# Pooling per tile of 128 tokens in the output projection, in place of pieces of 512 during latent projection

**Profile.** The page is one execution under the profiler, slowest core; times in us unless marked ns, Lnnn a source line. Parts: engine busy times, 40 slices in busy tenths (PEclk is TensorE's granted clock), DMA queues, the critical chain, the costliest instruction groups (busy, mean ns, idle before and its releaser), DMA issues. The chain is left out here.

```text
span 3884.8 us, 54537 instructions
## 1 busy us (share of the span) xinstructions
PE 3566.5 (92%) x19090; PEld 3095.3 (80%) x19090; DVE 2028.4 (52%) x3177; ACT 1882.6 (48%) x3261; POOL 1272.9 (33%) x1006
## 2 busy tenths in 40 slices
PE   8999798998999999979983899999999999999993
PEld 6999676666777777757762899999999999999992
DVE  3332345777888888832227544444444444444443
ACT  4333223886888888843330343443443443433433
POOL 1111045886888888942221000000000000000000
PEclk9999898998999999989995899999999999999996
DMA  7444699531222222035641445545544445445447
GB/s 244 157 157 90 208 379 330 109 69 26 50 50 44 45 44 50 6 112 179 181 149 44 152 141 162 156 146 162 151 150 138 144 151 161 152 150 162 148 122 276
DMA packets 368694, 539.12 MB, mean 139 GB/s; under 512 B 39618, under 2 KB 257010, under 8 KB 365566
## 3 DMA queue, kind: packets, MB, share of 16 engines
q1 hardware_dynamic: 340356, 448.80, 37.5%
q0 software_dynamic: 13824, 50.34, 5.4%
q10 hardware_dynamic: 14336, 37.77, 2.5%
HBM read 394.27 MB, written 142.48 MB: 138 GB/s over the span
## 5 line engine op out<-in xcount | busy, mean ns | idle before, releaser
L1531 POOL TENSOR_TENSOR att_pr<-att_e,att_pr 128x512 fp32r<-128x512 f32 x640 | 816.5, 1300 | 170.5 <-ACT att_pr L1384 161.4
L2246 POOL DMA_INDIRECT s_x<-moe_ye,moe_to_add x48 | 92.9, 1935 | 1438.1 <-DVE moe_ye L2467 1429.0
L1449 DVE TENSOR_REDUCE att_mx<-att_m_ps 128x1 f32<-128x512 f32 x640 | 423.2, 682 | 77.0 <-PE att_m_ps L1262 68.7
L2405 DVE TENSOR_TENSOR keep_wl<-keep_raw,keep_wh 128x1024 fp32r<-128x1024 f32 x380 | 440.0, 1221 | 33.6 <-ACT keep_wh L2335 33.5
L2335 ACT ACTIVATE keep_wh<-keep_raw 128x1024 fp32r<-128x1024 f32 x380 | 369.9, 1045 | 123.0 <-PE moe_d_ps L2312 123.0
L1378 ACT ACTIVATE att_e<-att_s_ps 128x512 f32<-128x512 f32 x640 | 379.0, 592 | 75.3 <-PE att_s_ps L1289 42.1
L1384 ACT ACTIVATE att_pr<-att_e 128x512 fp32r<-128x512 f32 x640 | 402.9, 630 | 17.9 <-issue 2.6
L1471 DVE TENSOR_TENSOR att_acc_ps<-att_acc_ps,att_e 128x512 f32<-128x512 f32 x544 | 374.7, 689 | 12.9 <-ACT att_e L1378 6.7
L2362 ACT ACTIVATE moe_silu<-moe_a_ps 128x384 f32<-128x384 f32 x128 | 63.0, 492 | 652.4 <-PE moe_u_ps L2285 652.4
L2443 DVE TENSOR_TENSOR moe_hf<-moe_u_ps,moe_silu 128x384 f32<-128x384 f32 x128 | 71.4, 558 | 543.6 <-ACT moe_silu L2362 543.5
L2283 PE MATMUL moe_a_ps<-moe_xh,keep_wh 128*128 128x384 f32 x1024 | 345.5, 337 | 2.1 <-DVE moe_xl L2413 2.1
(11 more groups left out here) (284 smaller groups left out, 7722.9 us busy)
## 6 DMA issues: line engine op xcount, KB each, us to landing
keep_raw<-w_gate SPq DMA_DIRECT2D x64, 1024.0 KB, 5.1
keep_raw<-w_up SPq DMA_DIRECT2D x64, 1024.0 KB, 7.6
keep_raw<-w_down SPq DMA_DIRECT2D x64, 1024.0 KB, 6.3
inp_raw<-w_ada SPq DMA_DIRECT2D x48, 512.0 KB, 6.0
s_ct<-inp_ct SPq DMA_DIRECT2D x24, 640.0 KB, 3.1
prj_ct<-s_ct SPq DMA_DIRECT2D x6, 2560.0 KB, 12.4
s_kn<-prj_out SPq DMA_DIRECT2D x24, 512.0 KB, 9.4
s_qn<-prj_out SPq DMA_DIRECT2D x24, 512.0 KB, 9.3
```

What stands on the lines that cost most here:

```text
L1449: nc.vector.tensor_reduce(mx[:, u % CB, u // CB:u // CB + 1], m_ps[u % MB][:, :], AX, ALU.max).then_inc(max_part, 1)
L1531: nc.gpsimd.tensor_tensor(pr[:, s % RING, 1, :], e[:, s % RING, :], pr[:, s % RING, 0, :].bitcast(F32), ALU.subtract).then_inc(lo_done, 1)
L2405: nc.vector.tensor_tensor(wl[:, s, part, :], raw[:, s, part, :], wh[:, s, part, :].bitcast(F32), ALU.subtract).then_inc(w_lo_done, 1)
```

**Starting point.**

| what | value |
|---|---|
| median of three runs | 3889.8 us |
| the profiled execution | 3886.55 us, span 3884.8 us |
| busy in the span: TensorE, VectorE, ScalarE, GpSimd | 92%, 52%, 48%, 33% |
| moved by DMA | 539.12 MB |
| latent projection, 500 to 540 us: TensorE / VectorE / GpSimd busy | 40.00 / 20.29 / 13.98 us |
| same stretch: DMA share, rate | 1.03, 400 GB/s |
| output projection, 1850 to 1900 us: TensorE / VectorE / GpSimd busy | 48.39 / 12.49 / 14.63 us |
| same stretch: DMA share, rate | 0.58, 178 GB/s |

**Reference program.**

```python
for g, w in enumerate((2, 4, 8, 16)):
    lo = jnp.clip(t - w // 2, 0, s)
    hi = jnp.clip(t + (w - w // 2), 0, s)
    means.append((cs_g[:, hi] - cs_g[:, lo]) / (hi - lo))   # cs: running sum over tokens
d = mean - ug                                               # ug: the 512 columns u
y = einsum('bsgc,gcd->bsgd', d, w_pool) * pool_scale
x = x + g1 * (concat([att, y], -1) @ w_out)
```

**Patch.** The pooling jobs leave latent projection, with their fetches, stores and buffers; `s_diff` is gone. `s_ut` gets 8 zero columns at both ends of each group of tokens, written in the input projection. In output projection SyncE loads, for each tile, 144 columns of `s_ut` (128 and 8 on either side) for all four channel groups as the last of the tile's loads, and VectorE makes sums, mean and difference for all of them in nine instructions, with a table of inverse counts (`inverse`, loaded at the stage's start). ScalarE's split waits for them. The loop over blocks is unrolled for the first group of tokens.

```diff
 # latent projection: removed
-            for n, (g, c, o) in enumerate(JOBS):          # GpSimd
...
-            def fetch(n):                                 # SyncE
...
-            def store_diff(n):
...
-            def difference(n):                            # VectorE
...
 # output projection, SyncE
-                    sp.dma_start(mix[:, u, KA:KD], w["s_diff"][:, :, bass.ds(r * 2 * P + u * P, P)]
-                                 .rearrange("c p t -> p c t")).then_inc(mix_in[u], 16)
+                    if before is not None:
+                        sp.wait_ge(diff_done, 2 * r - (1 - u))
+                    at = r * 2 * P + u * P + 2 * HALO * g
+                    sp.dma_start(ut[:, u], w["s_ut"][:, :, bass.ds(at, SPAN)].rearrange("c p t -> p c t")
+                                 ).then_inc(ut_in[u], 16)
 # ScalarE
             def mix_high(r, u, first):
                 act.wait_ge(att_scaled, 2 * r + u + 1)
+                act.wait_ge(diff_done, 2 * r + u + 1)
 # VectorE
+            def pool(r, u):
+                n = 2 * r + u
...
+                dve.wait_ge(ut_in[u], 16 * r + 16)
+                if not isinstance(n, int) or n:
+                    dve.wait_ge(diff_done, n)
+                src = ut[:, u]
+                for level in range(KA):
+                    reach = 1 << level >> 1
+                    lo, hi = 2 * reach + (level == 0), SPAN - 2 * reach + (level > 0)
+                    back, ahead = (reach, reach) if level else (1, 0)
+                    nc.vector.tensor_tensor(total[:, level], src[:, 0, HALO - back:HALO + P - back],
+                                            src[:, 0, HALO + ahead:HALO + P + ahead], ALU.add).then_inc(total_done, 1)
+                    if level < KA - 1:
+                        dst = sums[level]
+                        nc.vector.tensor_tensor(dst[:, :, lo:hi], src[:, 1:, lo - back:hi - back],
+                                                src[:, 1:, lo + ahead:hi + ahead], ALU.add).then_inc(level_done[level], 1)
+                        dve.wait_ge(level_done[level], n + 1)
+                        src = dst
+                dve.wait_ge(total_done, KA * n + KA)
+                nc.vector.tensor_tensor(total[:], total[:], inverse[:, edge], ALU.mult).then_inc(mean_done, 1)
+                dve.wait_ge(mean_done, n + 1)
+                nc.vector.tensor_tensor(mix[:, u, KA:KD], total[:], ut[:, u, :, HALO:HALO + P],
+                                        ALU.subtract).then_inc(diff_done, 1)
             def body(r, g, before, last=False):
+                if not last:
+                    pool(r + 1, 0)
                 mix_low(r, 1, before is None)
...
                     nc.vector.tensor_scalar(xn[:, u, :], x1[:, u, :], ms[:, u:u + 1], None,
                                             ALU.mult).then_inc(xn_done, 1)
+                if not last:
+                    pool(r + 1, 1)
...
+            dve.wait_ge(inverse_in, 16)
+            for u in range(2):
+                pool(0, u)
             mix_low(0, 0, True)
```

More of the change, by code:

```diff
@@ L53 @@
 QUADS, QUAD = 4, 32
+HALO = max(WINDOWS) // 2
 def sequence(sem, start=0):
@@ L144, in in_proj @@
         eps = m.sb("eps", [P, 1])
+        zeros = m.sb("zeros", [P, UG * TB, 2 * HALO])
         t_ps = [m.ps(f"t_ps{i}") for i in range(2)]
@@ L165, in in_proj @@
         eps_set = m.sem("eps_set")
+        zeros_set = m.sem("zeros_set")
+        halo_stored = m.sem("halo_stored")
         x_squared = m.sem("x_squared")
@@ L243, in _ @@
             sp.dma_start(rope[:], w["k_rope"].rearrange("t p a c -> p t a c")).then_inc(rope_loaded, 16)
+            sp.wait_ge(zeros_set, 1)
+            for at, size in ((0, HALO), (STARTS[1] + HALO, 2 * HALO), (TOKENS + 3 * HALO, HALO)):
+                sp.dma_start(w["s_ut"][:, :, at:at + size].rearrange("g p t -> p g t"), zeros[:, :, 0:size]
+                             ).then_inc(halo_stored, 16)
             for n in range(TILES):
@@ L252, in _ @@
                 sp.wait_ge(u_copied, n + 1)
-                sp.dma_start(w["s_ut"][n % TB * UG:(n % TB + 1) * UG, :, b * T:(b + 1) * T].rearrange("g p t -> p g t"),
+                at = b * T + HALO * (1 + 2 * group(b))
+                sp.dma_start(w["s_ut"][n % TB * UG:(n % TB + 1) * UG, :, at:at + T].rearrange("g p t -> p g t"),
                              ut[:, n % 2]).then_inc(u_stored[n % 2], 16)
@@ L260, in _ @@
             sp.wait_ge(gates_stored, 64)
+            sp.wait_ge(halo_stored, 48)
             for i in range(2):
@@ L267, in _ @@
             m.clear_last(pool)
+            nc.gpsimd.memset(zeros[:], 0.0).then_inc(zeros_set, 1)
             for b in range(NB):
@@ L657, in latent_proj @@
     H = ROPE // 2
-    PAD = max(WINDOWS) // 2
-    SPAN = BANK
-    JOBS = [(g, c, o) for g in (1, 0) for c in range(len(WINDOWS)) for o in range(0, SEQS[g], SPAN)]
     ORDER = []
@@ L666, in latent_proj @@
     PER = len(ORDER)
-    JOBS_PER = len(JOBS) // NB
-    POINTS = [PER * (i + 1) // JOBS_PER - 2 for i in range(JOBS_PER)]
     SIMPLE = [i for i, (kind, _) in enumerate(ORDER) if kind in "kqv"]
@@ L685, in latent_proj @@
         qf = m.sb("qf", [P, BANK])
[L686 to L690, removed]
         ps = [m.ps(f"ps{i}") for i in range(BANKS)]
@@ L706, in latent_proj @@
         stored = [m.sem(f"stored{i}") for i in range(SLOTS)]
-        edge_in = m.sem("edge_in")
         ahead_in = m.sem("ahead_in")
@@ L710, in latent_proj @@
         rows_stored = m.sem("rows_stored")
[L711 to L717, removed]
         block = ctx.enter_context(nc.Block())
-        def ends_of(n):
-            g, _, o = JOBS[n]
-            return o == 0, o + SPAN == SEQS[g]
         def cut(raw, k, heads, c0, c1):
@@ L763, in _ @@
             m.clear_last(pool)
[L764 to L773, removed]
             for i in range(2):
                 nc.gpsimd.memset(rows[:, i, :].bitcast(F32), float(i)).then_inc(rows_set, 1)
-            for n in range(2):
-                set_pads(n)
@@ L779, in _ @@
-            pool.wait_ge(edge_in, 16)
-            for n, (g, c, o) in enumerate(JOBS):
[L781 to L810, removed]
@@ L821, in load @@
                              w["s_ct"][b * TB:(b + 1) * TB].rearrange("t p c -> p t c")).then_inc(ct_in[b % 2], 16)
-            def fetch(n):
[L825 to L832, removed]
-            def store_diff(n):
[L835 to L839, removed]
             load(0)
-            for n in range(2):
-                fetch(n)
             sp.dma_start(qraw[:], w["w_uq"][0].rearrange("(k p) n -> p k n", p=P)).then_inc(q_in, 16)
@@ L847, in _ @@
                 sp.dma_start(sin[i * ROPE:(i + 1) * ROPE, :], w["k_rope_t"][ROPE:, :]).then_inc(tabs_in, 16)
-            sp.dma_start(edge[:].rearrange("p a b -> p (a b)"), w["k_edge"].partition_broadcast(P)).then_inc(edge_in, 16)
             load(1)
@@ L854, in _ @@
                 for at, (kind, i) in enumerate(ORDER):
[L855 to L859, removed]
                     slot = SLOT.get(kind, 0) + i
@@ L887, in _ @@
             sp.wait_ge(ahead_in, 16 * (HEAD_LOADS - 1))
-            for i in range(2):
-                sp.wait_ge(diff_stored[i], 16 * len(JOBS) // 2)
         @block.tensor
@@ L963, in _ @@
                                                ALU.subtract).then_inc(w_lo_done, 1)
-            def difference(n):
[L966 to L971, removed]
             dve.wait_ge(tabs_in, 2 * 16 * (P // ROPE))
@@ L978, in _ @@
                 for n, (kind, i) in enumerate(ORDER):
-                    if n in POINTS:
-                        difference(JOBS_PER * b + POINTS.index(n))
                     q = b * PER + n
@@ L1557, in out_proj @@
     KA = HEADS * VD // P
+    SPAN = P + 2 * HALO
     with ExitStack() as ctx:
@@ L1563, in out_proj @@
         mix = m.sb("mix", [P, 2, KD, P])
+        ut = m.sb("ut", [P, 2, KA, SPAN])
+        sums = [m.sb(f"sums{i}", [P, KA - 1 - i, SPAN]) for i in range(KA - 1)]
+        total = m.sb("total", [P, KA, P])
+        inverse = m.sb("inverse", [P, 3, KA, P])
         rden = m.sb("rden", [P, 2, KA, P])
@@ L1583, in out_proj @@
         att_scaled = m.sem("att_scaled")
+        ut_in = [m.sem(f"ut_in{i}") for i in range(2)]
+        inverse_in = m.sem("inverse_in")
+        level_done = [m.sem(f"level_done{i}") for i in range(KA - 1)]
+        total_done = m.sem("total_done")
+        mean_done = m.sem("mean_done")
+        diff_done = m.sem("diff_done")
         mix_hi_done = m.sem("mix_hi_done")
@@ L1604, in over_blocks @@
             body(0, 0, None)
[L1605 to L1609, removed]
+            for r in range(1, SPLIT + 1):
+                body(r, int(r == SPLIT), 0)
+            with eng.Fori(SPLIT + 1, BLOCKS - 2) as r:
                 body(r, 1, 1)
+            body(BLOCKS - 2, 1, 1)
             body(BLOCKS - 1, 1, 1, last=True)
@@ L1614, in _ @@
         def _(sp):
+            sp.dma_start(inverse[:].rearrange("p a c t -> p (a c t)"), w["k_inverse"].partition_broadcast(P)
```

(23 more changed lines are left out.)

**Effect.** Slower: a run takes 1.8% more time than it did.

The changed kernel takes 3960.97 us (median of four runs, 3957.04 to 3962.26) against 3889.49 us before (median of four runs). The ratio is 1.0183, 95% interval 1.0165 to 1.0201: slower by 71 us.

What follows compares the result with a forecast made beforehand. The prediction took latent projection as bound by transfers and output projection by TensorE. Ten blocks at 7 us plus 12 us of fill made 82 us lost, less 18 us gained: net 64 us, so 3954 us, range 3905 to 3990.

Steps and rivals of the forecast that it cites:

- Main cause: Output projection: VectorE's in-order pooling of tile (r+1, 0) waits for a late load, holding back TensorE's split; 7 us a block.
- The sum of a block: Output projection: 17.8 + 4 of pooling + 1.2 of split + about 11 of matmuls = 34 us instead of 26.2.
- The fill: Start of output projection: two poolings stand ahead of the first split, costing 12 us.
- The gain in latent projection: Latent projection, bound by transfers: 24 stores and 24 loads fewer, with the drain at its end, gain 18 us.
- The other side: Output projection: input lands near 9 us after the mark, pooling hides under TensorE; about 3872 us; chance of faster 0.09.

**Why the prediction was right.**

The prediction said 3954 us (3905 to 3990), slower; the changed kernel measured 3960.97 us against 3889.49. The blocks of the output projection lost 82.1 us, because VectorE stands at the pooling of a late input ahead of a split that TensorE is due to use; latent projection gained 18.5 us, because its transfers are gone.

**Main cause: right.** The prediction said that VectorE, working in its program's order, would stand at the pooling of the next block's first tile, whose input lands late, with the split that TensorE needs in this block behind it. Moving that pooling alone behind the split and one gate multiplication, with the same work and loads, brought the kernel from 3961.0 to 3886.4 us and a block of the output projection from 34.3 to 26.6 us (26.2 before). Issuing its load earlier, with the order kept, brought 3894.3 us and 27.3 us a block. Cutting the pooling to one of nine instructions, in the same place behind the same load, brought only 3948.5 us. So the loss is an order of instructions that puts a wait for a late load ahead of work that is due. The work on VectorE and the halo do not make it by themselves: with the input there in time, all of the work in the same place cost about 1 us a block. The Trainium skill, "TensorE: Matmul & The Clock Gate", section "Architectural detail: the array is 16× 32×32, not 1× 128×128", states that VectorE's queue is strictly first in, first out; the trace agrees, with VectorE idle for 4.97 us (1908.37 to 1913.34) though the split behind the pooling had its input, the high part, which ScalarE began at 1908.45 and made in 1.06 us.

**The sum of a block: close, with luck, from terms that cancelled.** Counted from the block's mark (the second gate multiplication of the block before), it was 17.8 us to the landing + 4 of pooling + 1.2 of split + 11 of matmuls = 34, then 7 us a block over before, because the load might land 2 to 3 us earlier. Measured: 15.7 + 3.7 + 1.2 + 13.5 = 34.1 of 34.3 us, or 8.1 us over before. The load did land 2 us earlier, but the reason given, that the loads of the other tile now come later, does not by itself bring that: with the pooling cut to one of nine instructions those loads are nearly as late (19.8 us after the mark, against 20.9 in the changed kernel and 9.9 before), and the input still landed at 17.8 us. What goes with the landing in the blocks shown is when ScalarE's stores of the normed tile (`xn`) start: 1.8 us ahead of the load before and 0.4 us ahead of it with one instruction, 9.4 us from issue to use in both; 2.6 us behind it in the changed kernel, 7.3 us. No run moves the stores alone, so the cause stays open. The two issues in the kernel before:

```profile
1869.51 1.80 ACTq L1727 DMA_DIRECT2D s_xn<-outp_xn  x2
...
1872.88 1.20 SPq L1624 DMA_DIRECT2D outp_mix<-s_att  x1
```

What was mis-sized is the tile's matmuls: after 5.35 us without work on TensorE the granted clock was 0.50 for 4.35 us, with matmuls 0.43 us apart instead of 0.23 us, and then 1.00; the tile takes 13.5 us where the other tile of the block takes 11.2 us at 1.00 throughout. The levels are 1.2 and 2.4 GHz. The same page of the Trainium skill, section "What's actually happening", names these two levels, the lower one after idling; the trace agrees, and with the wait down to 0.41 us in the kernel with the early load the granted clock was 1.00 through the block. Over the stage, with its ten such blocks, that came to 82.1 us; the prediction had 70.

**The fill: too high.** 12 us were taken, without a sum, for the two poolings ahead of the first split; the gap between attention's last multiplication and the first of the output projection grew by 7.0 us (17.6 to 24.6). The two poolings took 9.0 us there (1694.49 to 1703.46), but the 2.4 us in which GpSimd's scaling and ScalarE's split stood there before (1705.28 to 1707.73) now pass beside them.

**The gain in latent projection: right.** Estimated 18 us, as the stage was bound by transfers and TensorE's work would become the next limit; measured 18.5 us (199.7 to 181.2). With the 24 loads and 24 stores put back and no work on them, 17.1 us were lost again. The 18 had no sum behind it: 10.8 us came from the multiplications (185.1 to 174.3) and 7.7 from the drain after them (14.6 to 6.9).

**The other side** would have been pooling hidden under TensorE, with the input there 9 us after the mark, at about 3872 us. Issuing the load earlier made that case: pooling ended in time, with TensorE waiting 0.41 us for the split, but the kernel took 3894.3 us, not 3872. In that run's trace latent projection keeps its gain (453.8 to 634.5, 180.7 us); the fill (24.7 us against 17.6) and the output projection's blocks (14.7 us, of which 4.9 in the first and about 1 in each of the others) give all of it back. That path had left out the fill, which the prediction itself priced.

**What stays open:** attention took 4.9 us longer in the changed kernel's trace, and between 4 and 10 us longer in the traces of the four further kernels (1045.3 to 1051.1 against 1041.1 us), with unchanged code. There is one trace of before, the five others differ by 5.8 us among themselves, and the times of before ranged from 3882 to 3906 us beside them, so this is not put down to the change.

**What to carry to other kernels.**

Work that is moved to an engine with room has to be placed by when its input lands, not by when its output is needed: on an engine that works in order, anything that waits for a late load holds back all that follows, and the engine's low busy share does not show it. Read the landing from who goes on after the load, count from the block's mark, and put the new work behind everything that is due before that, or issue the load earlier. Here the stage with a DMA share of 1 paid for its transfers, and work on idle engines was nearly free in it (at most 1.4 us net); the one bound by TensorE paid for a stall of 5.35 us and then 2.3 us more for the lower clock behind it.

**What the runs showed of the hardware.**

Taking work away ahead of a wait can lengthen the wait: with 3.1 us of pooling less ahead of the split, the input landed 2 us later in its block (17.8 us after the mark against 15.7), and a block gained 1.0 us. Why it landed later is not shown.

VectorE's sums, additions of two operands in SBUF, are held here until GpSimd's instruction has ended. In the kernel with the pooling moved behind the split and the gate multiplication, the first two sums took 1.16 and 1.69 us in one block, where they take 0.29 and 0.60 us in the changed kernel. Timeline of VectorE and GpSimd in two blocks of that kernel:

```profile
1745.93 2.37 POOL L1579 TENSOR_TENSOR outp_x<-outp_gated,outp_x 128x1024 f32<-128x1024 f32 x1 [10.51 <-DVE outp_gated L1725]
1746.00 2.44 DVE L1705 TENSOR_TENSOR outp_total<-outp_ut 128x128 f32<-128x128 f32 x1 [0.16 <-DMA outp_ut<-s_ut]
...
1906.01 2.38 POOL L1579 TENSOR_TENSOR outp_x<-outp_gated,outp_x 128x1024 f32<-128x1024 f32 x1 [9.44 <-DVE outp_gated L1725]
1907.38 1.16 DVE L1705 TENSOR_TENSOR outp_total<-outp_ut 128x128 f32<-128x128 f32 x1 [1.45 <-DMA outp_ut<-s_ut]
1908.34 1.35 POOL L1569 TENSOR_TENSOR outp_mix<-outp_mix,outp_rden 128x512 f32<-128x512 f32 x1
1908.46 1.69 DVE L1709 TENSOR_TENSOR outp_sums<-outp_ut 128x429 f32<-128x429 f32 x1
1910.19 0.29 DVE L1705 TENSOR_TENSOR outp_total<-outp_sums 128x128 f32<-128x128 f32 x1
```

A sum that starts 0.07 us after GpSimd's addition takes 2.44 us, one that starts 1.37 us after it 1.16 us; they end 0.14 and 0.15 us after the addition's end (1748.30 and 1908.39), and the second sum of the later block 0.46 us after the end of the scaling (1909.69). The next sum, at 1910.19, has its usual 0.29 us. So the length of such a sum is mostly waiting, though the profile shows it as busy time. The Trainium skill, "SBUF — State Buffer", section "SBUF: two separate sides", states that the two engines share a port pair, that the one that starts first holds it for the whole instruction, and that the other fully blocks; the trace agrees, as in nine blocks the first sum ends 0.14 to 0.16 us after GpSimd's addition, whether it starts 0.07 or 1.74 us after it.
